# ScalarE copies part of the turned attention weights, and x, latents and rotary keys lie by group in memory

## The diff under test

Two things. First, in the attention stage the copy of turned weights out of bank 6 is done by ScalarE (signal `a_tc`) in those steps whose entry is W or the first of two parts of a P block, and by VectorE (`d_tc`) in all others; whoever waited for the copy waits for the one that makes it. Second, the layout in memory: x comes as one tensor for each group (`x_nat[g]`, and `x_smp` for the samples), in which each partition's share of a load lies in one piece: 8 KB for a load of four tiles of 512 slots (2 KB pieces before), 1 KB for the samples (256-byte pieces before). The latents are stored to `ckv_out[g]` in pieces of 8 KB (2 KB before) and the samples' to `ckvs_out` in 1 KB (256 bytes before); the rotary keys go to `kr_out` in 1 KB pieces (256 bytes before). The bytes are the same. The rearrangement on the host is outside the measured time.

```diff
--- before.py
+++ after.py
@@ -61,7 +61,7 @@
     **dict.fromkeys(("p_cn", "p_f", "p_pv", "p_ql", "p_suv", "p_t"), "pe_attn"),
-    **dict.fromkeys(("a_al", "a_cn", "a_exp", "a_kv", "a_os", "a_ql", "a_suv"), "act_attn"),
+    **dict.fromkeys(("a_al", "a_cn", "a_exp", "a_kv", "a_os", "a_ql", "a_suv", "a_tc"), "act_attn"),
     **dict.fromkeys(("d_acc4", "d_l", "d_n0", "d_n1", "d_n2", "d_nm", "d_os", "d_rc", "d_sl", "d_sr", "d_tc"), "dve_attn"),
     **dict.fromkeys(("p_dn", "p_gu", "p_out", "p_ple", "p_st"), "pe_last"),
     **dict.fromkeys(("a_F", "a_fT", "a_h2b", "a_rl", "a_rt", "a_s", "a_sg", "a_sqf", "a_sqh", "a_sqy", "a_y"), "act_last"),
@@ -149,7 +149,8 @@
     def dout(name, shape):
         return nc.dram_tensor(name, list(shape), F32, kind="ExternalOutput").ap()
 
-    xT_nat = din("xT_nat", [16, 128, NNAT])
+    x_nat = din("x_nat", [4, 128, 8192])
+    x_smp = din("x_smp", [128, 1024])
     xT_own = din("xT_own", [16, 128, NOWN])
     pT_own = din("pT_own", [128, 2, NOWN])
     c_ckv = din("c_ckv", [4, 4096, 512])
@@ -181,8 +182,10 @@
     w_ple_p = din("w_ple_p", [16, 128, 2304])
 
     y_out = dout("y_out", [16, 128, NOWN])
-    ckv_out = dout("ckv_out", [512, NNAT])
-    kr_out = dout("kr_out", [NNAT, 64])
+    ckv_out = dout("ckv_out", [4, 128, 2048])
+    ckvs_out = dout("ckvs_out", [128, 256])
+    kr_out = dout("kr_out", [128, 1024])
+    krs_out = dout("krs_out", [64, 64])
     gp_out = dout("gp_out", [4, 128, 256])
     gs_out = dout("gs_out", [4, 4, 128, 256])
 
@@ -309,17 +312,17 @@
                 if n >= 7:
                     pi, pk = divmod(n - 7, 4)
                     sp.wait_ge(*at("d_xn", (pi, pk * 4 + 3)))
-                sp.dma_start(out=XC[n % 7].v(slice(None), slice(0, GW[g])), in_=xT_nat[kg * 4:kg * 4 + 4, :, GS[g]].rearrange("k p t -> p k t")).then_inc(*sig(f"ld_x{n % 8}", gi, 16))
+                sp.dma_start(out=XC[n % 7].v(slice(None), slice(0, GW[g])), in_=(x_nat[g] if g < 4 else x_smp)[:, kg * 4 * GW[g]:(kg + 1) * 4 * GW[g]].rearrange("p (k t) -> p k t", k=4)).then_inc(*sig(f"ld_x{n % 8}", gi, 16))
 
             def store_latents(gi):
                 g = GRP[gi]
                 sp.wait_ge(*at("d_kr", gi))
                 if g < 4:
-                    sp.dma_start(out=kr_out[GS[g], :].rearrange("(s p) c -> p s c", p=128), in_=KRA.v()).then_inc(*sig("st_kr", gi, 16))
+                    sp.dma_start(out=kr_out[:, g * 256:(g + 1) * 256].rearrange("p (s c) -> p s c", c=64), in_=KRA.v()).then_inc(*sig("st_kr", gi, 16))
                 else:
-                    sp.dma_start(out=kr_out[GS[g], :], in_=KRA.v(0, p=slice(0, 64))).then_inc(*sig("st_kr", gi, 16))
+                    sp.dma_start(out=krs_out, in_=KRA.v(0, p=slice(0, 64))).then_inc(*sig("st_kr", gi, 16))
                 sp.wait_ge(*at("d_ko", (gi, 3)))
-                sp.dma_start(out=ckv_out.rearrange("(m p) t -> p m t", p=128)[:, :, GS[g]], in_=KO[gi % 2].v(slice(None), slice(0, GW[g]))).then_inc(*sig(f"st_ckv{gi % 2}", gi, 16))
+                sp.dma_start(out=(ckv_out[g] if g < 4 else ckvs_out).rearrange("p (m t) -> p m t", m=4), in_=KO[gi % 2].v(slice(None), slice(0, GW[g]))).then_inc(*sig(f"st_ckv{gi % 2}", gi, 16))
 
             for n in range(7):
                 load_x(n)
@@ -1157,6 +1160,23 @@
                 turns.setdefault(e + 3, []).append(("O", x[1]))
         turn_log = [t for e in range(NE + 6) for t in turns.get(e, [])]
         turn_at = {t: i for i, t in enumerate(turn_log)}
+
+
+        by_act = {t for e in range(NE) for t in turns.get(e, []) if t[0] == "T" and (entries[e][0] == "W" or entries[e][0] == "P" and entries[e][3] == 0 and entries[e][4] == 2)}
+        copied = lambda t: ("a_tc" if t in by_act else "d_tc", t)
+
+
+        def turned_to(e):
+            if entries[e][0] == "P":
+                i = p_idx[e]
+                return PTB[i % 3].v(slice(0, width(e))), ("p_pv", p_ents[i - 3]) if i >= 3 else None
+            i = s_idx[e]
+            place = PTS[i % 2].v() if width(e) == 1024 else PTS[i % 2].v(slice(0, 128), p=slice(0, 64))
+            return place, ("p_f", w_entry(*divmod(i - 2, 5))) if i >= 2 else None
+
+        def turned_from(e):
+            return PSB[6].v(slice(0, 128), p=slice(0, 64)) if width(e) == 64 else PSB[6].v(slice(0, width(e)))
+
         p_ents = [e for e, x in enumerate(entries) if x[0] == "P"]
         p_idx = {e: i for i, e in enumerate(p_ents)}
         s_ents = [e for e, x in enumerate(entries) if x[0] in "SN"]
@@ -1285,7 +1305,7 @@
                 else:
                     _, s, c = x
                     q = s_entry(s, c)
-                    pe.wait_ge(*at("d_tc", ("T", q)))
+                    pe.wait_ge(*at(*copied(("T", q))))
                     P = PTS[s_idx[q] % 2]
                     if c == 0:
                         pe.wait_ge(*at("a_cn"))
@@ -1300,7 +1320,7 @@
             def turn(t):
                 i = turn_at[t]
                 if i:
-                    pe.wait_ge(*at("d_tc", turn_log[i - 1]))
+                    pe.wait_ge(*at(*copied(turn_log[i - 1])))
                 else:
                     pe.wait_ge(*at("a_cn"))
                 if t[0] == "T":
@@ -1326,7 +1346,7 @@
 
             def weighted(e):
                 _, h, b, pt, npt, k0, nk = entries[e]
-                pe.wait_ge(*at("d_tc", ("T", e)))
+                pe.wait_ge(*at(*copied(("T", e))))
                 u = u_idx[(h, b)]
                 if pt == 0 and u:
                     pe.wait_ge(*at("a_os", units[u - 1]))
@@ -1372,7 +1392,17 @@
                 nm = stat(0, u_idx[(x[1], x[2])]) if x[0] == "P" else stat(3, s_idx[e])
                 act.activation(out=PB[i % 3].v(slice(0, w)), in_=ring[e % 3][:, 0:w], func=AF.Exp, bias=nm, scale=-1.0, accum_out=stat(1, i)).then_inc(*sig("a_exp", e))
 
+            def turned(t):
+                place, before = turned_to(t[1])
+                act.wait_ge(*at("p_t", t))
+                if before:
+                    act.wait_ge(*at(*before))
+                act.copy(out=place, in_=turned_from(t[1])).then_inc(*sig("a_tc", t))
+
             for e in range(NE + 6):
+                for t in turns.get(e, []):
+                    if t in by_act:
+                        turned(t)
                 if e < NE:
                     x = entries[e]
                     if x[0] in "KV":
@@ -1460,22 +1490,10 @@
             def turned(t):
                 dve.wait_ge(*at("p_t", t))
                 if t[0] == "T":
-                    e = t[1]
-                    w = width(e)
-                    if entries[e][0] == "P":
-                        i = p_idx[e]
-                        if i >= 3:
-                            dve.wait_ge(*at("p_pv", p_ents[i - 3]))
-                        dve.tensor_copy(out=PTB[i % 3].v(slice(0, w)), in_=PSB[6].v(slice(0, w))).then_inc(*sig("d_tc", t))
-                    else:
-                        i = s_idx[e]
-                        if i >= 2:
-                            s, c = divmod(i - 2, 5)
-                            dve.wait_ge(*at("p_f", w_entry(s, c)))
-                        if w == 64:
-                            dve.tensor_copy(out=PTS[i % 2].v(slice(0, 128), p=slice(0, 64)), in_=PSB[6].v(slice(0, 128), p=slice(0, 64))).then_inc(*sig("d_tc", t))
-                        else:
-                            dve.tensor_copy(out=PTS[i % 2].v(), in_=PSB[6].v()).then_inc(*sig("d_tc", t))
+                    place, before = turned_to(t[1])
+                    if before:
+                        dve.wait_ge(*at(*before))
+                    dve.tensor_copy(out=place, in_=turned_from(t[1])).then_inc(*sig("d_tc", t))
                 elif t[0] == "M":
                     h, half = divmod(t[1], 2)
                     b = 0 if half else 4
@@ -1508,7 +1526,8 @@
                 if 2 <= e < NE + 2 and entries[e - 2][0] in "PSN":
                     sums(e - 2)
                 for t in turns.get(e, []):
-                    turned(t)
+                    if t not in by_act:
+                        turned(t)
                 if e < NE and entries[e][0] == "W":
                     gathered(e)
             dve.drain().then_inc(*sig("end4_dve"))
@@ -2012,7 +2031,8 @@
         xs_c = xsm[4 * c:4 * c + 4].reshape(64, D)
         m = dict(shared)
         slots = xp[b] if p else np.concatenate([np.zeros((128, D), np.float32), xp[b][:1920]], axis=0)
-        m["xT_nat"] = f32(np.concatenate([slots, xs_c], axis=0).T.reshape(16, 128, NNAT))
+        m["x_nat"] = f32(slots.reshape(4, 512, 16, 128).transpose(0, 3, 2, 1).reshape(4, 128, 8192))
+        m["x_smp"] = f32(xs_c.reshape(64, 16, 128).transpose(2, 1, 0).reshape(128, 1024))
         xo = np.concatenate([xp[b].reshape(16, 128, D)[own].reshape(1024, D), xs_c], axis=0)
         m["xT_own"] = f32(xo.T.reshape(16, 128, NOWN))
         po = np.concatenate([pp[b].reshape(16, 128, 256)[own].reshape(1024, 256), psm[4 * c:4 * c + 4].reshape(64, 256)], axis=0)
@@ -2055,13 +2075,15 @@
             j = 2 * i + p
```

(10 more changed lines are left out.)

## What the kernel has to compute

```python
a = rms_norm(h, g_pre_mix); z = a @ w_in          # x normed and projected
c_kv = rms_norm(c_kv, g_kv)                        # output: latents (512 per token)
k_r = apply_rope(k_r, cos, sin)                    # output: rotary key (64 per token)
...
s = einsum('bqhc,bkc->bhqk', q_lat, ckv) + einsum('bqhr,bkr->bhqk', q_rope, kr)
p = softmax(where(mask, s * MLA_SCALE, -inf))      # prompt: block-causal; sample: all keys
o = einsum('bhqk,bkc->bqhc', p, ckv)
```

## Baseline

| | |
|---|---|
| median of 3 runs | 2227.71 us |
| profiled execution, its own time | 2225.01 us |
| its span on the slowest core | 2223.5 us |
| spans of the 8 cores | 2208.4 to 2223.5 us |
| granted TensorE clock of the cores | 0.980 to 0.987 |
| busy: TensorE / VectorE / ScalarE | 92% / 39% / 28% |
| moved by DMA, mean | 233.54 MB, 105 GB/s |

### One profiled run, no edit

One profiled execution on the slowest core, in us unless ns is written; L12 is line 12 of the kernel. 1 busy time (PEld: TensorE's weight loads), 2 busy tenths in 40 slices (PEclk: granted clock), 3 DMA queues, 4 the chain that ended last, 5 costly groups with the idle time before them and its releaser, 6 DMA issues.

```text
span 2223.5 us, 37763 instructions; the slowest of 8 cores (2208.4 to 2223.5 us)
## 1 busy us (share of the span) xinstructions
PE 2039.1 (92%) x13908; PEld 1231.9 (55%) x13908; DVE 867.5 (39%) x1701; ACT 633.4 (28%) x1282; POOL 107.1 (5%) x189
## 2 busy tenths in 40 slices
PE   4979989999787777779999999999999999999999
PEld 2435544444454444456666666666666666666565
DVE  3767633333355555524652222232222100001563
ACT  2545423332444434425731111111111111111321
POOL 0000000001010000000000000000000000000100
PEclk9999989999999999989999999999999999999999
DMA  8564153264656756465656676634434323432842
GB/s 203 178 134 98 39 114 57 49 125 65 109 85 102 120 94 105 68 198 126 188 127 102 114 118 106 113 71 76 76 68 84 73 55 76 79 69 62 262 138 74
DMA packets 93459, 233.54 MB, mean 105 GB/s; under 512 B 11040, under 2 KB 57120, under 8 KB 83744
## 3 DMA queue, kind: packets, MB, share of 16 engines
q0 software_dynamic: 43728, 157.53, 40.4%
q1 hardware_dynamic: 49552, 73.60, 10.5%
HBM read 353.87 MB, written 44.58 MB: 179 GB/s over the span
## 4 chain that ended last, share of the span: by engine, by line
PE 83%; DVE 6%; issue 5%; DMA 3%; ACT 3%; DVEq 0%; ACTq 0%; SPq 0%
PE ps L1695 54%; PE ps L384 18%; PE ps L1223 8%; PE ps L1315 2%; DMA arena<-xT_nat 2%; DMA ckv_out<-arena 1%; DVE arena L1469 1%; DVE arena L1425 1%; ACT arena L657 0%; ACT arena L1373 0%; DVE arena L1416 0%; DVE arena L1418 0%; ACT arena L661 0%; DMA arena<-st_in 0%; ACT arena L663 0%
## 5 line engine op out<-in xcount | busy, mean ns | idle before, releaser
L1695 PE MATMUL ps<-arena 128*128 128x364 bf16 (+1 forms) x7998 | 1240.5, 317 | 13.0 <-DVE arena L1927 5.8
L1695 PEld LDWEIGHTS ps<-arena 128*128 128x128 bf16 x7998 | 779.9, 98 | 473.3 <-issue 21.2
L384 PE MATMUL ps<-arena 128*128 128x512 bf16 (+8 forms) x2972 | 488.9, 327 | 57.9 <-DVE arena L846 26.1
L384 PEld LDWEIGHTS ps<-arena 128*128 128x128 bf16 (+3 forms) x2972 | 253.2, 106 | 285.4 <-issue 104.6
L1223 PE MATMUL ps<-arena 128*128 128x128 bf16 (+3 forms) x2044 | 260.6, 281 | 25.4 <-DVE arena L1469 18.5
L1898 DVE TENSOR_TENSOR arena<-ps,arena 128x364 f32<-128x364 f32 (+1 forms) x132 | 70.7, 535 | 441.4 <-PE ps L1695 432.5
L1817 ACT ACTIVATE arena<-arena 128x364 f32<-128x364 f32 (+1 forms) x132 | 66.9, 507 | 540.6 <-DVE arena L1898 540.6
L1223 PEld LDWEIGHTS ps<-arena 128*128 128x128 bf16 x2044 | 147.2, 101 | 100.1 <-issue 38.4
L1373 ACT ACTIVATE arena<-ps,arena 128x1024 bf16<-128x1024 f32 (+4 forms) x116 | 104.7, 905 | 163.0 <-DVE arena L1420 92.2
L1921 DVE TENSOR_TENSOR arena<-arena 128x364 f32<-128x364 f32 (+1 forms) x45 | 24.1, 536 | 283.8 <-ACT arena L1832 283.8
L1315 PE MATMUL ps<-arena 128*128 128x128 bf16 x704 | 59.4, 223 | 56.1 <-ACT arena L1373 16.6
(11 more groups left out here) (152 smaller groups left out, 1033.4 us busy)
## 6 DMA issues: line engine op xcount, KB each, us to landing
arena<-w_gu_p POOLq DMA_DIRECT2D x44, 1024.0 KB, 10.0
arena<-w_down_p POOLq DMA_DIRECT2D x15, 1408.0 KB, 9.7
arena<-xT_nat SPq DMA_DIRECT2D x16, 1024.0 KB, 7.1
arena<-c_ckvT POOLq DMA_DIRECT2D x16, 1024.0 KB, 15.3
arena<-c_ckv POOLq DMA_DIRECT2D x16, 1024.0 KB, 11.2
wple_d<-w_ple_p POOLq DMA_DIRECT2D x16, 576.0 KB, 13.2
arena<-wple_d POOLq DMA_DIRECT2D x16, 576.0 KB, 5.8
wo_d<-w_out_p POOLq DMA_DIRECT2D x16, 512.0 KB, 5.8
```

Source lines behind the costliest of these rows:

```text
L384: return pe.matmul(out, lhsT=lhsT, rhs=rhs, start=start, stop=stop, skip_group_check=True)
L1695: return pe.matmul(out, lhsT=lhsT, rhs=rhs, start=start, stop=stop, skip_group_check=True)
```

## On the chip

The edit saved 0.8% of the run time.

The kernel takes 2209.49 us (median of four runs, 2207.56 to 2210.86). As a ratio to the kernel before, measured beside it, that is 0.992 (95% interval 0.9901 to 0.994): faster by some 18 us.

What follows compares the result with a forecast made beforehand. The prediction took TensorE to set the pace, standing still at start-up, latent store and attention. It summed 9 + 7 + 8 = 24 us, less a few that other waits take back, to 2207 us, between 2192 and 2222.

Steps and rivals of the forecast that it cites:

- 9 us at the start: Start-up: sample loads in 1 KB pieces land earlier, so the 12.6 us load starts earlier; TensorE's first long run gains 9 us.
- 7 us at a latent store: Latent store: waits of 8.5 us on ScalarE and 9.3 us on VectorE for the output buffer shrink with 8 KB pieces, 7 us.
- 8 us in attention: Attention: VectorE skips copies ahead of the second reduce, 15 us in eight heads and some more; half comes through, 8 us.
- half of 15 us: Attention: skipped copies free VectorE about 1.9 us a head, 15 us in eight; half was taken to come through, 8 us.
- the 56.1 us that TensorE stood before turns: Attention: TensorE's idle time before turns, named beside ScalarE's 92.2 us wait for VectorE's combined smallest value.
- the strongest way to the other side: Start bound by bytes, store's wait moved by weight loads, ScalarE's longer copies delaying exponentials: time 2240 us; slower had 0.06.
- some more: Attention, the sample's steps: VectorE saves further copy time there beyond the 15 us in eight heads; no size given.
- the sample loads should land some 12 us earlier: Start-up: sample loads in 1 KB instead of 256-byte pieces, four times fewer, land some 12 us earlier.
- the store should be over in time: Latent store: with 8 KB pieces instead of 2 KB it finishes before its output buffer is reused, worth 7 us.

## Review

### Why the prediction came out right in total and wrong in its terms

The prediction was 2207 us, as 9 us at the start, 7 us at a latent store and 8 us in attention. The kernel takes 2209.5 us, inside its range, but two of the three terms were too large and the third too small, and their errors nearly cancelled: that the total came so close is luck. The main cause of the gain is in attention: with ScalarE's copies alone, on the old layout, the kernel took 2212.59 us against 2226.4 for the kernel before measured beside it (ratio 0.9938, 0.9922 to 0.9955), and the attention stage fell from 403.2 to 388.7 us on the mean of the cores. With the layout alone it took 2220.1 us (ratio 0.9973, 0.9961 to 0.9985).

- **Attention, forecast 8 us, measured 14.5 us.** The step that failed is that this term counted one way only. The prediction saw that VectorE's copy stood ahead of the second reduce of a block, so that the exponentials began late, and put half of 15 us on it. That way holds, and about to that size: with VectorE given a copy of equal length that nobody reads in each place, attention went back from 388.7 to 397.3 us, 8.6 us, and the time from a block's first reduce to its exponential, which had fallen from 3.77 to 3.54 us in 32 blocks (7 us in all), was 3.76 again. But some 5.9 us of the gain stayed, and those were not in the sum. They are the other side of the same queue: a turn that ended while VectorE was busy, as with a 1.22 us reduce, waited for it, and TensorE, which needs the bank for its next turn and the copy for its product, waited too. ScalarE, idle just then, begins 0.15 us after the turn, where VectorE began 2.12 us after it in the same step (the first part of the 1536-key block in the third head). TensorE's waits for such copies went from 47.1 to 32.5 us on the mean of the cores and stayed at 32.0 with the unread copies, so 15 us less of these waits is worth only about 6 us of the attention stage. The split is rough: each length is of one execution, two executions of the same attention code were 1.4 us apart, and the time with the unread copies is hardly apart from the kernel before (ratio 0.9987, 0.9974 to 1.0).
- **A slip in the sum.** From 0.69 us for 1024 columns, the copies of 1024, 768, 512 and 256 come by width to 1.7 us a head, 14 in eight; their own means (0.69, 0.55, 0.42 and 0.28 us) do give 1.9 us and 15.
- **Where the prediction looked for it.** It set the 56.1 us that TensorE stood before turns beside ScalarE's wait. They did not shrink (62.8 us after); the waits for the copy ahead of the other matmuls did, 18.5 us before and 1.5 after.
- **The slower copy.** ScalarE's copy of 1024 columns takes 1.01 us and VectorE's 0.69, as the prediction had it (about 1.0), and it does not hold up the exponentials, which the strongest way to the other side named: they begin sooner after a block's first reduce, 3.55 us in the kernel after and 3.77 before. ScalarE got 38 us busier over the stage (166.3 to 204.3 us on core 7), VectorE 21 us less, and TensorE's busy time stayed (303.7 to 304.9 us).
- **The sample's steps, "some more".** Moved alone, these 16 copies gave 8.0 us, and the 31 of the blocks 16.7; together they gave 14.5. The copies of the blocks carry the gain, and the others add nothing to it that was measured here: with them TensorE waits 32.5 us for copies, without them 29.0. Why the 16 gain when they go alone stays open.
- **Start, forecast 9 us, measured about 4.5.** The step that failed: "the sample loads should land some 12 us earlier". They landed at 24 us in 1 KB pieces as they had in 256-byte pieces. They were held back by the weights for the first projection, which were asked for at the same time: with those held until the samples were in, the samples landed by 9 us, and the time did not change for it (ratio 0.9963 against 0.9973 for the layout alone), since the chain then waited 20.9 us for the weights. What did come earlier is the last load of the first large group. It was issued near 29.3 us in both kernels, not earlier as forecast, and landed 9.8 us later in 8 KB pieces, 12.4 us later in 2 KB pieces (core 7), while between 29.3 and 42 us the DMA engines, busy for a share of 1.00 and 0.98 of it, moved 330 GB/s in place of 300. TensorE's first long run began at 46.0 us in place of 50.8 on that core; with the layout alone it began at 46.8 us in place of 49.8 on the mean of the cores. The Trainium skill ("DMA: Bandwidth & Descriptors", Queues, rings and completion order) says that each DMA engine takes turns between the queues that have work for it; the trace agrees in so far as the samples' landing moved with the traffic of the other queue and not with the size of their own pieces.
- **The latent store, forecast 7 us, measured about 3.** The wait itself shrank as forecast (from 8.5 to 1.6 us on ScalarE, each on the slowest core). The step that failed is "the store should be over in time", with nothing else to wait for and the same on every core. On the slowest core of the kernel after, VectorE waits 5.2 us for the store of the rotary keys instead. In the kernel before, four of the cores waited 4.8 to 10.6 us for the latents' store on ScalarE, and began attention at 563.0 to 567.4 us; the other four waited 2.8 to 4.1 us for the rotary keys and began at 553.3 to 559.3. At the last store of the rotary keys, the cores of the kernel before stood between 158.8 and 168.8 us; with the layout alone between 158.9 and 161.3. The latest core gained 7.5 us there, start and store together (16 forecast), of which 4.3 us were there at the first of these stores and 3.2 came after it; the earliest gained nothing, and 5.9 us were left when the slowest core began attention. As the time is that of the slowest core, the layout gives 6 to 7 us though the front is only 2.7 us shorter on the mean.
- **Given back.** On core 7, the slowest after, the last stage took 1256.9 us against 1252.2 before, with a store of the hidden state on the chain that landed 15.7 us after its issue; before, the longest took 12.3 us on that core and no engine waited. TensorE stood still 3.9 us behind it. On the mean of the cores the last stage was 1.1 us longer. Why it was late, on cores 6 and 7 alone, was not tried. Waits on the chain there (start, length, what):

```profile
1067.10 0.84 SPq L1673
1067.99 1.05 SPq L1673
1069.09 0.83 SPq L1673
1070.07 15.75 DMA h_d<-arena
```

### What to carry to other kernels

Where a short step of one engine (here a copy of 0.3 to 0.7 us) stands in order between two long ones, look at both sides: what the long step behind it delays, and how long the short one waits for the long step ahead of it. Here both costs went when another engine that was idle at that moment took it, though it needed half as long again. But a wait that vanishes is not the time that is won: it is worth only what no other wait takes back. Before smaller or larger DMA pieces are given a price, look at what else is in flight: here the sample's loads, beside the weights on another queue, landed at 24 us in pieces of either size. And with several cores, read a wait on all of them before it goes into a sum, since only that of the slowest counts.

### What the runs showed that was not expected

Moving more was not moving better: 31 copies shortened attention by 16.7 us, 47 copies by 14.5, and the 16 others alone by 8.0. Each figure is the mean of eight cores of one execution, and the times of 31 and of 47 overlap (ratios 0.9923 and 0.9938, each within 0.0017), so only that the gains don't add is shown.

The cores of one program, with the same work, began attention up to 14 us apart in the kernel before (553.3 to 567.4 us). With the new layout alone they were 6 us apart (555.3 to 561.5) and in the kernel after 7 (554.6 to 561.7). The other versions bear it out: the four with the old layout were 10 to 18 us apart, the other one with the new layout 6. Which of the larger pieces, those of the loads or of the stores, does how much of it was not tried.
